# Nine sums of squares of the MLP blocks: three bf16 products over an exact split in place of one f32 product

### Which function is being tuned?

```python
def rmsnorm(x, g):
    xf = x.astype(jnp.float32)
    y = xf * lax.rsqrt(jnp.mean(xf * xf, axis=-1, keepdims=True) + EPS)
    return (y * g.astype(jnp.float32)).astype(x.dtype)
...
    x = x + g1 * m
    h = rmsnorm(x, norm2_g) * (1 + sc2) + sh2
    f = jnp.square(jax.nn.relu(h @ w_up)) @ w_down
    x = x + g2 * f
...
    y_prompt = rmsnorm(xp, final_g)
    y_sample = rmsnorm(xs, final_g)
```

### Which lines change?

The sums of the second norm for blocks 2 to 5 and of the final norm for blocks 0 to 4, nine in all, no longer go to TensorE as f32. VectorE splits the tile of sums into three bf16 parts: hi = bf16(x), x - hi in place, mid = bf16 of that, lo = the rest. TensorE multiplies each by a bf16 matrix of ones and adds them up in the same bank. The four steps stand between VectorE's evictions, one after each: of up groups 0 to 3 for the final norm, of up groups 28 to 31 for the second. The final-norm sum moves from behind up group 1 to behind up group 5, the second-norm sum from behind up group 29 to behind down group 0; what ScalarE and VectorE do with them moves accordingly. The final-norm sum of the last block and the second-norm sums of blocks 0 and 1 stay f32.

```diff
@@ -259,16 +259,20 @@
         ident = fl(VEC + 4 * NV, 128, BF16)
         mask_p = fl(VEC + 4 * NV + 256, 128, BF16)
         mask_s = fl(VEC + 4 * NV + 512, 128, BF16)
-        wgz = r3(fl(take(256), 128, BF16), 8)
+        WGZ = take(256)
+        wgz = r3(fl(WGZ, 128, BF16), 8)
+        ones_b = fl(WGZ, 128, BF16)
         wgzr2 = r3(fl(take(512), 256, BF16), 2)
         wgu = fl(take(512), 256, BF16)
         modT = r4(fl(take(3264), 816), 6, 8)
         scT = r3(fl(take(272), 136, BF16), 8)
-        S_p = fl(take(1024), 256)
+        SP0 = take(1024)
+        S_p = fl(SP0, 256)
         NAF = take(2560)
         Ssum = fl(NAF, 256)
         S_bf = [r3(fl(NAF + 1024 + i * 512, 256, BF16), 2) for i in range(3)]
         naccf = fl(NAF, 384)
+        sp3 = [fl(o, 384, BF16) for o in (X0 + 15360, NAF + 1536, SP0)]
         nacc = fl(take(1536), 384)
         ones_f = fl(take(512), 128)
         eqlb = [r3(fl(take(128), 32), 2) for i in range(2)]
...
@@ -590,7 +594,10 @@
 
             def n2ss(b):
                 T = MB[b][1]
-                e.wait_ge(sem("q_add2"), 7 * (b + 1))
+                if b >= 2:
+                    e.wait_ge(sem("d_sp"), 8 * (b - 1))
+                else:
+                    e.wait_ge(sem("q_add2"), 7 * (b + 1))
                 if b == 0:
                     bank = 4
                     e.wait_ge(sem("a_el"), 18)
...
@@ -600,7 +607,12 @@
                         e.wait_ge(sem("d_out"), 36)
                     else:
                         e.wait_ge(sem("a_fl"), b - 1)
-                e.matmul(pbs[bank][:, 0:T], lhsT=ones_f, rhs=nacc[:, 0:T], start=True, stop=True).then_inc(sem("p_n2"), 1)
+                if b < 2:
+                    e.matmul(pbs[bank][:, 0:T], lhsT=ones_f, rhs=nacc[:, 0:T], start=True, stop=True).then_inc(sem("p_n2"), 1)
+                else:
+                    for i in range(3):
+                        ins = e.matmul(pbs[bank][:, 0:T], lhsT=ones_b, rhs=sp3[i][:, 0:T], start=(i == 0), stop=(i == 2))
+                    ins.then_inc(sem("p_n2"), 1)
 
             def up(b, f):
                 T = MB[b][1]
...
@@ -648,9 +660,12 @@
             def fss(b):
                 T = MB[b][1]
                 if b < 5:
-                    e.wait_ge(sem("q_addf"), 7 * (b + 1))
+                    e.wait_ge(sem("d_sp"), 8 * b + 4)
+                    e.wait_ge(sem("q_ob"), 1)
                     e.wait_ge(sem("a_n2l"), b + 2)
-                    e.matmul(pbs[7][:, 0:T], lhsT=ones_f, rhs=naccf[:, 0:T], start=True, stop=True).then_inc(sem("p_fs"), 1)
+                    for i in range(3):
+                        ins = e.matmul(pbs[7][:, 0:T], lhsT=ones_b, rhs=sp3[i][:, 0:T], start=(i == 0), stop=(i == 2))
+                    ins.then_inc(sem("p_fs"), 1)
                 else:
                     e.wait_ge(sem("q_addf"), 41)
                     e.wait_ge(sem("a_fl"), 5)
...
@@ -783,12 +798,12 @@
             for b in range(NMB):
                 for f in range(18 if b == 0 else 0, 32):
                     up(b, f)
-                    if f == 1 and b:
+                    if f == 5 and b:
                         fss(b - 1)
-                    if f == 29 and 0 < b < 5:
-                        n2ss(b + 1)
                 for j in range(8):
                     down(b, j)
+                    if j == 0 and 0 < b < 5:
+                        n2ss(b + 1)
                     if b == 0 and j == 2:
                         n2ss(1)
             fss(5)
...
@@ -1103,12 +1118,10 @@
             for b in range(NMB):
                 for f in range(16 if b == 0 else 0, 32):
                     relu(b, f)
-                    if f == 2 and b:
+                    if f == 6 and b:
                         fln(b - 1)
                     if 20 <= f < 28 and 0 < b < 5:
                         sq2(b + 1, f - 20)
-                    if f == 30 and 0 < b < 5:
-                        n2ln(b + 1)
                 for j in range(8):
                     if b == 0:
                         if j < 2:
...
@@ -1119,9 +1132,11 @@
                         elif j >= 4:
                             bias2(1, 2 * j - 8)
                             bias2(1, 2 * j - 7)
-                    elif b < 5 and j < 4:
-                        bias2(b + 1, 2 * j)
-                        bias2(b + 1, 2 * j + 1)
+                    elif b < 5 and 1 <= j < 5:
+                        if j == 1:
+                            n2ln(b + 1)
+                        bias2(b + 1, 2 * j - 2)
+                        bias2(b + 1, 2 * j - 1)
                     sqf(b, j)
             fln(5)
 
...
@@ -1400,6 +1415,37 @@
                     e.scalar_tensor_tensor(out=x[:, 0:SC], in0=ps[:, 0:SC], scalar=modT[:, 5, j, 0:1], in1=x[:, 0:SC], op0=ALU.mult, op1=ALU.add)
                     e.wait_ge(sem("d_rt"), j + 1)
                     e.tensor_tensor(out=x[:, SC:T], in0=t2, in1=x[:, SC:T], op=ALU.add).then_inc(sem("d_res"), 1)
+
+            def split_f(b, i):
+                T = MB[b][1]
+                if i == 0:
+                    e.wait_ge(sem("q_addf"), 7 * (b + 1))
+                    if b == 0:
+                        e.wait_ge(sem("s_gp"), 32)
+                        e.wait_ge(sem("p_o"), 17)
+                    else:
+                        e.wait_ge(sem("p_n2"), b + 2)
+                split(naccf[:, 0:T], T, 2 * b, i)
+
+            def split_n(b, i):
+                T = MB[b][1]
+                if i == 0:
+                    e.wait_ge(sem("q_add2"), 7 * (b + 1))
+                    e.wait_ge(sem("p_fs"), b - 1)
+                split(nacc[:, 0:T], T, 2 * b - 3, i)
+
+            def split(x, T, k, i):
+                hi, mid, lo = [t[:, 0:T] for t in sp3]
+                if i:
+                    e.wait_ge(sem("d_sp"), 4 * k + i)
+                if i == 0:
+                    e.tensor_copy(out=hi, in_=x).then_inc(sem("d_sp"), 1)
+                elif i == 1:
+                    e.tensor_tensor(out=x, in0=x, in1=hi, op=ALU.subtract).then_inc(sem("d_sp"), 1)
+                elif i == 2:
+                    e.tensor_copy(out=mid, in_=x).then_inc(sem("d_sp"), 1)
+                else:
+                    e.tensor_tensor(out=lo, in0=x, in1=mid, op=ALU.subtract).then_inc(sem("d_sp"), 1)
 
             def yf(b, kc):
                 T = MB[b][1]
...
@@ -1539,15 +1585,19 @@
             for b in range(NMB):
                 for f in range(18 if b == 0 else 0, 32):
                     act2(b, f)
-                    if b and 4 <= f < 12:
-                        yf(b - 1, f - 4)
+                    if b and f < 4:
+                        split_f(b - 1, f)
+                    if b and 8 <= f < 16:
+                        yf(b - 1, f - 8)
+                    if 0 < b < 5 and f >= 28:
+                        split_n(b + 1, f - 28)
                 for j in range(8):
                     if b == 0 and j >= 4:
                         n2m(1, 2 * j - 8)
                         n2m(1, 2 * j - 7)
-                    if 0 < b < 5 and j < 4:
-                        n2m(b + 1, 2 * j)
-                        n2m(b + 1, 2 * j + 1)
+                    if 0 < b < 5 and 1 <= j < 5:
+                        n2m(b + 1, 2 * j - 2)
+                        n2m(b + 1, 2 * j - 1)
                     res(b, j)
             T = MB[5][1]
             x8 = r3(fl(X2O[1], 8 * T), 8)
...
@@ -1791,6 +1841,8 @@
                     e.wait_ge(sem("s_x1"), 32)
                     for j in range(3, 8):
                         download(j)
+            e.wait_ge(sem("d_wgz"), 2)
+            e.memset(ones_b, 1.0).then_inc(sem("q_ob"), 1)
             for b in range(NMB):
                 if b < 5:
                     for i in range(7):
```

More of the change, by code:

```diff
@@ L297, in build_program @@
         names += ["d_gw", "d_wgz", "d_gz", "d_nbg", "d_bias", "d_hs", "d_sil", "d_mod", "d_vec", "d_att", "d_S", "d_Sb", "d_scan", "d_u", "d_z", "d_sr", "d_nm", "d_q", "d_k", "d_om", "d_yc", "d_out",
-                  "d_t", "d_sadd", "d_n2", "d_n2t", "d_n2s", "d_a", "d_res", "d_rt", "d_y"]
+                  "d_t", "d_sp", "q_ob", "d_sadd", "d_n2", "d_n2t", "d_n2s", "d_a", "d_res", "d_rt", "d_y"]
         names += ["q_ms", "q_tree", "q_tr", "q_S", "q_za", "q_tail", "q_og", "q_h", "q_us", "q_cv", "q_smul", "q_add2", "q_addf"]
```

### What does the profiler show before the change?

How to read it: one execution, slowest core, us unless ns; L and a number is a source line. 1 busy time by engine, 2 the same in 40 slices (tenths; PEclk the granted TensorE clock), 3 DMA queues, 4 the chain that set the end, 5 groups by cost and what they waited for, 6 DMA issues and landing times.

```text
span 861.1 us, 17035 instructions; the slowest of 8 cores (852.7 to 861.1 us)
## 1 busy us (share of the span) xinstructions
PE 792.5 (92%) x6120; PEld 553.3 (64%) x6120; DVE 418.3 (49%) x853; ACT 330.8 (38%) x664; POOL 226.2 (26%) x249
## 2 busy tenths in 40 slices
PE   0587999999999999995999999999999999999996
PEld 0365788878766778662665566556655665666885
DVE  0445895758659658642135431543154615431622
ACT  1456451524742636431333530353035304521422
POOL 5203432443546364111410301030103010201001
PEclk9998999999999999997999999999999999999999
DMA  9999938195231429997940200120012001100101
GB/s 183 180 180 192 190 66 206 47 180 152 99 102 74 124 65 156 176 175 196 161 84 38 110 2 1 52 96 2 1 70 78 1 1 74 50 1 1 74 2 50
DMA packets 22594, 79.46 MB, mean 92 GB/s; under 512 B 1904, under 2 KB 13040, under 8 KB 15984
## 3 DMA queue, kind: packets, MB, share of 16 engines
q0 software_dynamic: 5328, 37.78, 26.9%
q1 hardware_dynamic: 17184, 40.60, 13.9%
HBM read 96.03 MB, written 20.12 MB: 135 GB/s over the span
## 4 chain that ended last, share of the span: by engine, by line
PE 67%; DMA 10%; DVE 7%; ACT 7%; issue 5%; POOL 3%; another core or an unknown queue 1%; DVEq 0%; ACTq 0%; SPq 0%; POOLq 0%
PE pb L645 27%; PE pb L627 22%; PE pb L332 8%; DMA x1d<-mem 5%; PE pb L560 4%; DMA mem<-xpT 3%; PE pb L389 2%; DMA mem<-w_up 2%; POOL mem L1569 1%; ACT mem L1001 1%; POOL mem L1630 1%; ACT mem L912 1%; DVE mem L1252 1%; ACT mem L986 1%
## 5 line engine op out<-in xcount | busy, mean ns | idle before, releaser
L627 PE MATMUL pb<-mem 128*128 128x384 bf16 (+1 forms) x1536 | 241.0, 318 | 10.0 <-DMA mem<-w_up 9.9
L645 PE MATMUL pb<-mem 128*128 128x384 bf16 (+1 forms) x1536 | 237.1, 317 | 0.0
L627 PEld LDWEIGHTS pb<-mem 128*128 128x128 bf16 x1536 | 150.6, 98 | 99.1 <-issue 14.6
L645 PEld LDWEIGHTS pb<-mem 128*128 128x128 bf16 x1536 | 150.3, 98 | 85.9 <-issue 0.2
L332 PE MATMUL pb<-mem 128*128 128x256 bf16 (+1 forms) x1440 | 159.1, 269 | 11.4 <-ACT mem L912 7.3
L1384 DVE SCALAR_TENSOR_TENSOR mem<-pb,mem 128x384 bf16<-128x384 f32 (+1 forms) x192 | 102.0, 534 | 135.0 <-ACT mem L853 134.8
L332 PEld LDWEIGHTS pb<-mem 128*128 128x128 bf16 x1440 | 134.8, 99 | 35.3 <-issue 19.3
L853 ACT ACTIVATE mem<-pb 128x384 f32<-128x384 f32 (+1 forms) x192 | 90.1, 472 | 148.0 <-PE pb L627 114.9
L1396 DVE SCALAR_TENSOR_TENSOR mem<-pb,mem 128x384 f32<-128x384 f32 (+1 forms) x40 | 23.7, 591 | 142.8 <-PE pb L645 142.8
L861 ACT ACTIVATE mem<-mem 128x384 f32<-128x384 f32 (+1 forms) x48 | 24.2, 505 | 174.2 <-DVE mem L1396 140.3
L1662 POOL TENSOR_TENSOR mem<-mem 128x384 f32<-128x384 f32 (+1 forms) x35 | 33.6, 961 | 140.7 <-ACT mem L861 140.7
(11 more groups left out here) (149 smaller groups left out, 701.3 us busy)
## 6 DMA issues: line engine op xcount, KB each, us to landing
mem<-w_ada POOLq DMA_DIRECT2D x12, 1024.0 KB, 18.9
mem<-xpT SPq DMA_DIRECT2D x8, 1024.0 KB, 10.3
mem<-w_up POOLq DMA_DIRECT2D x8, 1024.0 KB, 16.7
mem<-w_down POOLq DMA_DIRECT2D x8, 1024.0 KB, 23.9
mem<-x1d SPq DMA_DIRECT2D x5, 1536.0 KB, 7.5
yT<-mem SPq DMA_DIRECT2D x10, 768.0 KB, 3.5
mem<-w_in POOLq DMA_DIRECT2D x6, 1024.0 KB, 55.2
x1d<-mem SPq DMA_DIRECT2D x10, 512.0 KB, 6.0
```

The source lines that it names most:

```text
L627: ins = e.matmul(pbs[f % 4][:, 0:T], lhsT=w[:, kc, :], rhs=h2T[b % 2][:, kc, 0:T], start=(kc == 0), stop=(kc == 7))
L645: ins = e.matmul(pbs[4 + g % 3][:, 0:T], lhsT=w[:, k, :], rhs=aT[:, k, 0:T], start=(k == 0), stop=(k == 31))
```

### How long did it take before?

| | |
|---|---|
| time, median of 2 runs | 876.16 us (862.0 and 890.32) |
| the profiled execution | 862.82 us, span of its slowest core 861.1 us |
| spans of the 8 cores | 852.7 to 861.1 us |
| mean granted TensorE clock of the 8 cores | 0.985 to 0.997 |
| TensorE (PE) busy | 792.5 us, 92% of the span |
| VectorE (DVE) busy | 418.3 us, 49% |
| ScalarE (ACT) busy | 330.8 us, 38% |
| GpSimd (POOL) busy | 226.2 us, 26% |
| chain that ended last | PE 67%, DMA 10%, DVE 7%, ACT 7% |
| of it on the lines of `down` and `up` | 27% and 22% |

### What happened to the run time?

With the change the kernel takes 891.77 us in the median of 11 runs (870.83 to 897.04), beside 875.32 us of the kernel before in 10 runs (862.0 to 891.18). That is slower by some 10 us: 862.0 to 864.4 us before, 870.8 to 874.8 after. The profiled execution took 867.72 us against 862.82.

The account below looks back on a forecast made before the run. TensorE, with practically no idle time in the MLP blocks, was taken as the bound: 862.8 us less 2.7 for nine cheaper sums and 1.4 of waits gives 858.7, say 858.5; in 8 of 10 cases 853 to 873.

Parts of the forecast that it names:

- moving the final-norm sum four groups later: Block heads: four more up groups cover TensorE's 2.6 us wait for GpSimd over five blocks; 1.4 us gained.
- The rival named in the prediction, evictions pushed past the ring: Block heads: VectorE's extra steps stall TensorE 1 to 2 us in each of five blocks; some 867 us; no separate chance.
- Three bf16 products for one f32: At nine norm sums: 0.48 us instead of 0.72; with the drain saving 0.3 us each, 2.7 us in all.
- draining the pipe: On TensorE before each of nine sums: about 0.06 us saved, an estimate from recorded starts.
- the split just fits in front of the sum: Block heads: split ready at 462.0 us, six up groups from about 454.3 end at 462.1.
- 1.2 us of wait for the split: Last block, groups only 256 wide, split not shorter: 1.2 us of TensorE's wait stays.

### Why was the prediction wrong?

The forecast was 858.5 us, faster by some 4 us; the kernel became slower by some 10 us (ratio 1.0118).

**The step that failed: moving the final-norm sum four groups later was booked as pure gain.** (In each block TensorE computes 32 up groups of 8 matmuls into a ring of four PSUM banks, which ScalarE and VectorE empty in order.) The prediction said that four up groups more in front of the sum cover the wait for GpSimd, and it had no term for what follows the sum. Behind it VectorE's eight multiplications moved from groups 4 to 11 to groups 8 to 15. They produce y of the block before; y is stored; into the emptied buffer the residual of the next block is loaded; its first square stands in ScalarE's fixed order behind the relu of group 20. Before the change that chain had almost no slack at ScalarE: the reload was issued 22.65 us after the block's head at 454.01 us, and ScalarE reached the square at 483.42 us, 29.4 us after the head, with the data only just there; in one of the four blocks it already waited 0.7 us on that core. With the multiplications four groups of 1.3 us later, and a head that is shorter by its old wait and the dearer sum, the reload is issued 26.85 us after the head, 4.2 us later than before. ScalarE then waits 5.61 us, its evictions with it, and of that 2.76 us reach TensorE through a ring of four banks. That is **the main cause of the measured outcome**: with the split fully in place and only the multiplications done two at a time, so that the last one is again behind group 11, the ratio went from 1.0118 to 0.9966 and the waits before group 25 vanished on all eight cores. In the trace of the change each of the 32 waits is, within some 0.1 us, the time by which the reload landed later than 31.4 us after the head; with the multiplications in pairs the reloads land by 30.4 us on the four cores whose mean clock is 0.984 to 0.990. The reverse holds too: the kernel before with only those multiplications four groups later ran at 1.0183, and the change's places without any split at 1.0073.

The transfer itself changed little: the 24 reloads of 1.5 MB took 6.3 us from issue to landing in the median before (6.0 to 7.5) and 6.6 us after (6.0 to 8.3). The lateness is mostly that of the issue, and the spread of the transfer sets how the waits differ. The Trainium skill (DMA: Bandwidth & Descriptors, Anatomy of one DMA) gives about 2.0 us plus bytes over 436 GB/s for one transfer issued by GpSimd, by which an estimate is 5.6 us; these reloads are issued by SyncE, and the traces lie above it.

**The rival named in the prediction, evictions pushed past the ring, had the right shape and the wrong cause and place.** It put the stall at the head of the block and on VectorE's split steps. The waits do name VectorE, but some 20 groups further on, while VectorE itself idles for ScalarE and ScalarE for a transfer. At the head of the wide blocks no up product waits at all; the 0.52 us at the head of the last block stands in the kernel without the split too. Splitting only the four second-norm sums cost nothing (0.9987, 0.9973 to 1.0001).

**Where the prediction was right, and where only its sums were.** Three bf16 products for one f32: 0.3 us each was forecast. With the four second-norm sums alone split, a block's period, from head to head, fell from 85.11 to 84.81 us. But only 0.16 us of this is the product: with everything at the later places and no split, the f32 sum took 0.65 us to the next product, against 0.49 for the three. The prediction took the 0.72 us of the kernel before for the price of the f32 sum, and added 0.06 us for draining the pipe in front of it; no run shows such a drain. What the trace shows is that the second-norm sum stood close behind GpSimd: it started at 494.48 us, 0.25 us after GpSimd's last addition ended (494.23), the same distance as at the head, where TensorE is seen to wait for that addition. That the later place removed a short wait here, and with it the other 0.14 us, is inferred from these rows and was not tested by itself. The Trainium skill (FP8 and Floating Point Precision, TensorE Precision Notes) has true FP32 take four passes; the trace agrees, 0.65 us for one f32 sum and 0.49 us for three bf16 products of the same width, both steps of 0.16 us a pass. That the split just fits in front of the sum in the wide blocks held: no wait at four of the five heads, and in the first of them the last split step ended 0.7 us before its product started. In the last, narrow block the forecast left 1.2 us of wait for the split; TensorE waits 1.3 us there, but that the two agree is luck. Only 0.77 us is the wait for the last split step; the other 0.52 us is a wait for an eviction that GpSimd's last addition held up, and it is there without the split as well. With the reload in time the whole came out 3 us faster, against the 4 forecast.

**Not in the prediction at all: the clock.** After 9 of 32 such waits the granted clock fell to 0.50, the lower of its two levels (1.2 of 2.4 GHz), and the next 56 matmuls took 10.6 to 12.1 us instead of 9.27. That is some 2 us a core, and more on the slowest one.

**What stays open.** The places without the split ran at 1.0073 and 1.0078, the change at 1.0118 and 1.0124: of the loss, some 4 us come only with the split present. Part is seen (0.8 us of waiting for the split in the last block; waits before group 25 longer by 0.4 to 1.2 us a core, along with reloads that took 0.4 to 1.0 us longer in sum; more slow stretches), the rest was not isolated. Nor is it shown why the reloads took longer.

### What carries over to other kernels?

Before moving a step later "because its result isn't needed yet", follow its output through the buffer it frees: store, reload, first reader, and the order of the engine that reads. Slack at the sum is not slack at the reload. An in-order engine that both evicts a ring and reads a late transfer turns the transfer's lateness, less the ring's depth, into a wait of TensorE; the wait is then written under the evicting engine's name, and has to be followed back until an engine is found that waited for something from outside.

### What did the runs show of the hardware?

- In otherwise full stretches TensorE's clock fell to its lower level after a wait of 1.97 us in a trace of the later places without the split, and after one of 2.04 us in a trace of the change, but not after waits of 2.91 and 3.19 us in the former trace. What decides between them these runs do not tell.
- A reload of 1.5 MB took 6.0 to 8.3 us from issue to landing in the one trace of the change, and up to 9.4 us in the other, which was also the one with the longest wait (4.76 us).
- On the first occasion the timed executions of the change lost twice what the profiled one did (10 us against 4.9). The waits depend on a transfer, and differ from core to core and from block to block (0.2 to 3.8 us in one trace); with eight cores the slowest sets the time, so a late transfer costs more than its mean wait. The kernel before, without such waits, stayed within 3 us on one chip in the runs that the ratio uses (862.05 to 865.0 us).
